# Moving filler matmuls between the two loops of the RWKV-7 preparation, and reordering ScalarE and VectorE there

**Profile.** One profiled execution on the slowest core, in us unless ns is written; L12 is line 12 of the kernel. 1 busy time (PEld: TensorE's weight loads), 2 busy tenths in 40 slices (PEclk: granted clock), 3 DMA queues, 4 the chain that ended last, 5 costly groups with the idle time before them and its releaser, 6 DMA issues.

```text
span 1557.2 us, 31383 instructions
## 1 busy us (share of the span) xinstructions
PE 1485.7 (95%) x12918; PEld 1150.2 (74%) x12918; DVE 837.0 (54%) x1657; ACT 420.0 (27%) x841; POOL 186.1 (12%) x246
## 2 busy tenths in 40 slices
PE   6999989999999999998999988999999999999997
PEld 4888468867766766876666756888788888888885
DVE  4554138734333436512777343677766666666663
ACT  3112173122222223312777552111311111111002
POOL 0000123423222313202200211000000000000000
PEclk9999999999999999999999999999999999999998
DMA  6222353321111036543400568242222222222321
GB/s 222 81 81 80 110 191 118 101 73 44 44 44 44 27 106 190 203 150 103 138 1 2 176 242 322 82 137 92 80 81 82 81 81 82 82 84 93 95 81 58
DMA packets 57898, 162.95 MB, mean 105 GB/s; under 512 B 7296, under 2 KB 20704, under 8 KB 56576
## 3 DMA queue, kind: packets, MB, share of 16 engines
q1 hardware_dynamic: 49184, 121.92, 24.8%
q0 software_dynamic: 7136, 35.73, 6.5%
q10 hardware_dynamic: 1440, 3.33, 0.6%
HBM read 142.96 MB, written 22.15 MB: 106 GB/s over the span
## 4 chain that ended last, share of the span: by engine, by line
PE 89%; ACT 2%; SPq 2%; issue 2%; DVE 2%; DMA 2%; ACTq 0%; DVEq 0%
PE acc L995 26%; PE acc L1117 14%; PE acc L1813 5%; PE acc L1841 5%; PE acc L1822 5%; PE acc L1866 3%; PE acc L1142 3%; PE acc L1080 2%; PE acc L1237 2%; PE acc L1578 2%; PE acc L1068 2%; PE acc L1602 2%; PE acc L1591 2%; PE acc L1251 1%; SPq L699 1%
## 5 line engine op out<-in xcount | busy, mean ns | idle before, releaser
L995 PE MATMUL acc<-sb_work,sb_ring 128*128 128x272 f32 x682 | 169.4, 392 | 0.0
L995 PEld LDWEIGHTS acc<-sb_work,sb_ring 128*128 128x128 f32 x682 | 129.6, 190 | 26.7
L2322 ACT ACTIVATE sb_omemT<-acc 128x272 f32<-128x272 f32 x74 | 29.3, 396 | 386.1 <-PE acc L1813 233.9
L995 PE MATMUL acc<-sb_work 128*128 128x272 f32 x530 | 133.0, 393 | 0.1
L995 PEld LDWEIGHTS acc<-sb_work 128*128 128x128 f32 x530 | 100.5, 190 | 21.5 <-issue 0.9
L1117 PE MATMUL acc<-sb_work,sb_ring 128*128 128x272 f32 x360 | 100.5, 408 | 0.7 <-issue 0.7
L1142 PE MATMUL acc<-sb_work,sb_ring 128*128 128x272 f32 x320 | 77.8, 395 | 1.8 <-ACT sb_work L2020 1.8
L1813 PE MATMUL acc<-sb_work,sb_ring 128*128 128x272 f32 x308 | 77.2, 393 | 1.0 <-issue 1.0
L1822 PE MATMUL acc<-sb_work,sb_ring 128*128 128x272 f32 x308 | 77.1, 392 | 0.0
L2570 DVE TENSOR_TENSOR sb_work<-acc,sb_cst 128x384 f32<-128x384 f32 (+1 forms) x41 | 22.6, 552 | 99.5 <-PE acc L1237 99.5
L1117 PEld LDWEIGHTS acc<-sb_work,sb_ring 128*128 128x128 f32 x360 | 63.7, 189 | 14.7 <-issue 1.6
(11 more groups left out here) (477 smaller groups left out, 2783.1 us busy)
## 6 DMA issues: line engine op xcount, KB each, us to landing
sb_ring<-w_stream SPq DMA_DIRECT2D x144, 512.0 KB, 3.5
sb_work<-pages SPq DMA_DIRECT2D x64, 192.0 KB, 4.0
branch_gates<-sb_work SPq DMA_DIRECT2D x24, 272.0 KB, 4.5
sb_work<-branch_gates POOLq DMA_DIRECT2D x8, 816.0 KB, 18.6
sb_ring<-w_stream SPq DMA_DIRECT2D x16, 384.0 KB, 3.1
sb_work<-mem_kT SPq DMA_DIRECT2D x8, 512.0 KB, 6.2
sb_work<-mem_v SPq DMA_DIRECT2D x8, 512.0 KB, 5.1
query_features<-sb_work SPq DMA_DIRECT2D x10, 272.0 KB, 4.5
```

The costliest lines, as they stand in the source:

```text
L995: mm = pe.matmul(out, w[:, q, :], x[q], start=q == 0, stop=q == n - 1)
```

**Old kernel.**

| | before |
|---|---|
| median of 3 runs | 1563.92 us |
| profiled execution | 1558.89 us, span 1557.2 us |
| TensorE matmuls busy | 1485.7 us, 95% |
| VectorE busy | 837.0 us, 54% |
| ScalarE busy | 420.0 us, 27% |
| GpSimd busy | 186.1 us, 12% |
| mean granted TensorE clock | 0.988 |
| chain that ended last, TensorE's share | 89% |

**Reference program.**

```python
def rwkv_prep(p, p_prev, mu, w0, w2, a0, a2, g2, k_k, k_a):
    ...
    w = (w0 + jnp.tanh(wd) @ w2).astype(jnp.float32)
    decay = jnp.exp(-jnp.exp(-jax.nn.softplus(-w) - 0.5))
    a = jax.nn.sigmoid(a0 + ad @ a2)
    g = jax.nn.sigmoid(gd) @ g2
    heads = lambda z: z.reshape(b, t, RWKV_HEADS, RWKV_HEAD_DIM)
    kk = heads((k * k_k).astype(jnp.float32))
    kk = kk / jnp.maximum(jnp.sqrt(jnp.sum(kk * kk, axis=-1, keepdims=True)), 1e-12)
    k = k * (1.0 + (a - 1.0) * k_a)
    return heads(r), heads(decay), heads(k), heads(v), kk, heads(a), g
```

**Change tried.** The numbers of filler steps are set anew, 206 in all as before: 60 instead of 28 up to the end of the low-rank loop, 146 instead of 178 behind it. ScalarE makes the square of a pair in that pair's turn; evicts two fillers between the logarithms; makes all six inverse norms ahead of the first exponentials; and makes each bonus factor with the exponentials of its pair. In the exponential loop it does all evictions of a pair behind the exponentials of the next. VectorE makes one scan ahead of the loop instead of two, takes the first pair's joins at its start, and has the other joins at other places of its order.

```diff
@@ -607,11 +607,11 @@
 
         plan(("lo", -1), 4)
         for i in range(PAIRS):
-            plan(("lo", i), 2)
-            plan(("kn", i), 2)
+            plan(("lo", i), 5 if i else 2)
+            plan(("kn", i), 5 if i else 4)
         for i in range(PAIRS):
-            plan(("ex", i), 28)
-        plan(("ex", PAIRS), 10)
+            plan(("ex", i), 21 if i else 32)
+        plan(("ex", PAIRS), 9)
         N_PREP = PLANNED[0]
         for c in range(NCH):
             for r, n in {0: 1, 2: 2, 3: 3, 4: 2, 5: 1, 6: 2, 7: 1, 8: 2, 9: 1, 10: 2, 11: 1, 12: 2, 13: 1, 14: 1}.items():
@@ -2020,63 +2020,42 @@
                     act.activation(fill_now[:, f % 2, half * HALF_T:(half + 1) * HALF_T], acc[3][:, half, 0:HALF_T],
                                    ACT.Copy, scale=fill_scale(f)).then_inc(fill_out, 1)
 
-            def k_square(i):
-                if i >= 2:
-                    act.wait_ge(kn_mm, i - 1)
-                act.activation(k_sq[:, i % 2, :], kT[:, i, :], ACT.Square, scale=v("kk", i)).then_inc(kn_sq, 1)
-
-            def bonus_factor(i):
-                if i >= 2:
-                    act.wait_ge(prep_done, i - 1)
-                act.activation(ka_a[:, i % 2, :], bT[:, i, :], ACT.Identity, scale=v("ka", i), bias=ka1[:, i:i + 1])
-
-            def exponentials(i):
-                act.wait_ge(ex_in, i + 1)
-                act.activation(e_up[:, i % 2, :], cums[:, i % 2, :], ACT.Exp, scale=-DECAY)
-                act.activation(e_dn[:, i % 2, :], cums[:, i % 2, :], ACT.Exp, scale=DECAY).then_inc(ex_out, 1)
-
-            def inverse_norm(i):
-                act.activation(k_norm[:, i, :], k_norm[:, i, :], ACT.Exp, scale=-0.5).then_inc(kn_inv, 1)
-
-            k_square(0)
             evict(("lo", -1))
             for i in range(PAIRS):
                 for x, (dst, bias) in enumerate(((zT, "w0"), (bT, "a0"))):
                     act.wait_ge(lo_mm, 2 * i + x + 1)
                     act.activation(h2(dst[:, i, :]), acc[x][:, :, 0:HALF_T], ACT.Sigmoid, bias=v(bias, i))\
                        .then_inc(lo_out, 1)
-                if i + 1 < PAIRS:
-                    k_square(i + 1)
+                if i >= 2:
+                    act.wait_ge(kn_mm, i - 1)
+                act.activation(k_sq[:, i % 2, :], kT[:, i, :], ACT.Square, scale=v("kk", i)).then_inc(kn_sq, 1)
                 act.activation(kkT[:, i, :], kT[:, i, :], ACT.Copy, scale=v("kk", i))
                 evict(("lo", i))
-                if i + 1 < PAIRS:
-                    evict(("kn", i))
-            act.wait_ge(lo_out, 2 * PAIRS)
-            bonus_factor(0)
-            bonus_factor(1)
+                evict(("kn", i))
+            act.wait_ge(kn_max, PAIRS)
             for i in range(PAIRS):
-                act.wait_ge(kn_max, i + 1)
                 ins = act.activation(k_norm[:, i, :], k_norm[:, i, :], ACT.Ln)
+                if i % 2 and i < PAIRS - 1:
+                    evict(("ex", 0), i // 2, i // 2 + 1)
             own(ins)
-            evict(("kn", PAIRS - 1))
-            evict(("ex", 0), 0, 1)
-            inverse_norm(0)
+            for i in range(PAIRS):
+                act.activation(k_norm[:, i, :], k_norm[:, i, :], ACT.Exp, scale=-0.5).then_inc(kn_inv, 1)
+            evict(("ex", 0), 2, 3)
             act.wait_ge(y_stored, 16)
+
+            def exponentials(i):
+                if i >= 2:
+                    act.wait_ge(prep_done, i - 1)
+                act.activation(ka_a[:, i % 2, :], bT[:, i, :], ACT.Identity, scale=v("ka", i), bias=ka1[:, i:i + 1])
+                act.wait_ge(ex_in, i + 1)
+                act.activation(e_up[:, i % 2, :], cums[:, i % 2, :], ACT.Exp, scale=-DECAY)
+                act.activation(e_dn[:, i % 2, :], cums[:, i % 2, :], ACT.Exp, scale=DECAY).then_inc(ex_out, 1)
+
             exponentials(0)
-            evict(("ex", 0), 1, 2)
-            inverse_norm(1)
-            evict(("ex", 0), 2, 3)
-            for i in range(2, PAIRS):
-                inverse_norm(i)
-            exponentials(1)
-            evict(("ex", 0), 3)
-            for i in range(1, PAIRS):
-                if i < PAIRS - 1:
-                    bonus_factor(i + 1)
-                evict(("ex", i), 0, 1)
+            for i in range(PAIRS):
                 if i < PAIRS - 1:
                     exponentials(i + 1)
-                evict(("ex", i), 1)
+                evict(("ex", i), 0 if i else 3)
             evict(("ex", PAIRS))
 
 
@@ -2502,33 +2481,34 @@
                    .then_inc(ex_in, 1)
 
             cumulate(0)
-            cumulate(1)
             for i in range(PAIRS):
                 up, down, ka_i = e_up[:, i % 2, :], e_dn[:, i % 2, :], ka_a[:, i % 2, :]
-                if 0 < i < PAIRS - 1:
+                if i < PAIRS - 1:
                     cumulate(i + 1)
+                if i == 0:
+                    join_fill(("ex", 0))
                 dve.wait_ge(kn_inv, i + 1)
                 own(dve.tensor_tensor(kkT[:, i, :], kkT[:, i, :], k_norm[:, i, :], ALU.mult))
                 dve.wait_ge(ex_out, i + 1)
                 own(dve.tensor_tensor(kT[:, i, :], ka_i, kT[:, i, :], ALU.mult))
                 dve.scalar_tensor_tensor(rk_r[:, i % 2, :], rT[:, i, :], v("rk", i), kT[:, i, :], ALU.mult, ALU.mult)\
                    .then_inc(bo_in, 1)
-                if i == 0:
+                own(dve.tensor_tensor(bT[:, i, :], bT[:, i, :], kkT[:, i, :], ALU.mult))
+                if i:
                     join_fill(("ex", i), 0, 1)
-                own(dve.tensor_tensor(bT[:, i, :], bT[:, i, :], kkT[:, i, :], ALU.mult))
                 dve.wait_ge(bo_in, i + 1)
                 dve.tensor_tensor(bT[:, i, :], bT[:, i, :], down, ALU.mult)
+                dve.tensor_tensor(kT[:, i, :], kT[:, i, :], down, ALU.mult)
+                dve.tensor_tensor(rT[:, i, :], rT[:, i, :], up, ALU.mult)
                 if i:
-                    join_fill(("ex", i), 0, 1)
-                dve.tensor_tensor(kT[:, i, :], kT[:, i, :], down, ALU.mult)
-                join_fill(("ex", i), 1, 2)
-                dve.tensor_tensor(rT[:, i, :], rT[:, i, :], up, ALU.mult)
+                    join_fill(("ex", i), 1, 2)
                 dve.tensor_copy(pend[:, i, 0:NCH], up[:, C - 1:TP:C])
                 dve.tensor_copy(pend[:, i, NCH:], up[:, TP + NQ - 1:T:NQ])
                 own(dve.scalar_tensor_tensor(zT[:, i, 1:T], kkT[:, i, 1:T], -1.0, up[:, 0:T - 1], ALU.mult, ALU.mult))
-                join_fill(("ex", i), 2)
                 dve.tensor_scalar(zT[:, i, 0:TP:C], kkT[:, i, 0:TP:C], -1.0, None, ALU.mult)
                 dve.tensor_scalar(zT[:, i, TP:T:NQ], kkT[:, i, TP:T:NQ], -1.0, None, ALU.mult)
+                if i:
+                    join_fill(("ex", i), 2)
                 dve.wait_ge(bo_mm, i + 1)
                 dve.tensor_tensor(h2(bonusT[:, i, :]), acc[2][:, :, 0:HALF_T], h2(vT[:, i, :]), ALU.mult)\
                    .then_inc(bo_out, 1)
```

**Effect.** Change in run time: +1.3%.

| | before | after |
|---|---|---|
| median | 1561.64 us (4 runs; 1563.92 us of the first three) | 1582.12 us (4 runs, 1579.85 to 1586.28) |
| ratio to before, 95% interval | | 1.0133 [1.0099, 1.0166] |
| profiled execution's span | 1557.2 us | 1584.2 us |
| TensorE / VectorE / ScalarE / GpSimd busy | 1485.7 / 837.0 / 420.0 / 186.1 us | 1494.1 / 831.1 / 419.5 / 181.9 us |
| preparation: first low-rank matmul to first transposes behind it | 117.9 us | 137.4 us |

What follows compares the result with a forecast made beforehand. The prediction took TensorE to set the pace in the preparation before, and VectorE to become the limit in pairs 1 to 5 after. Terms of -5.8 + 7 + 5 us gave about +6 us: 1570 us, range 1562 to 1578.

Steps and rivals of the forecast that it cites:

- a pause of 5.8 us given back: RWKV preparation: TensorE's 3.91 us wait for an eviction behind six logarithms, plus 1.92 us of slow matmuls, would go.
- 7 us for VectorE's becoming the limit in pairs 1 to 5: Second stage: VectorE needs 12.4 us in pairs 1 to 4, 10.5 in pair 5; 60 us where TensorE has 53.
- 5 us of waiting at pair 1's start: Second stage of the preparation: about 5 us of waiting at pair 1's start, added to the 60 us of pairs 1 to 5.
- the moved steps would run in the low-rank loop at their full price: Low-rank loop: thirty-two of the 206 filler steps move there, where TensorE is busy anyway, so nothing else is removed.
- both engines would wait for each other: Second stage: evictions behind exponentials that need VectorE's next scan, and earlier joins, make both engines wait for each other.
- put the joins earlier in VectorE's order: Second stage: joins stand earlier in VectorE's order, given as one reason for mutual waits; no size of its own.
- The strongest way to the other side: VectorE collides less with GpSimd's sums, keeps to 10.5 us a pair, 5.8 us stay gained: 1558 us; faster 0.04.
- clock loss behind pauses: Clock loss after each pause could make the kernel slower than a nearly unreachable gain over 0.5% suggests; no size given.

**Why the prediction was wrong.**

The forecast was 1570 us (1562 to 1578), 6 us above the 1563.92 us of the first runs, from three terms: a pause of 5.8 us given back, 7 us for VectorE's becoming the limit in pairs 1 to 5, and 5 us of waiting at pair 1's start. The kernel became 1.33% slower, 20.5 us in the medians.

The main cause of the measured outcome is that fillers are no longer taken out of their banks in step with their phases. A take-out is ScalarE's eviction or VectorE's join. With 21 steps a pair no longer holds one unit of seven phases, so finished phases wait in their bank for a take-out that stands late in the next pair's turn, TensorE pauses, and VectorE then waits for the head sum that TensorE runs behind the fillers. Pairs 1 to 5 have 35 steps (16.0 us) less than before and still took 70.3 us against 68.75. With nothing but the joins and three evictions moved to where their phases are done, same steps and same operations, they took 56.4 us, the preparation 123.6 us instead of 137.4, and the kernel 1563.9 us, 0.22% above the kernel before instead of 1.33%. So 13.8 of the 19.5 us that the preparation lost are shown to come from late take-outs. The other 5.7 us were not taken apart by a run: TensorE's waits in that version sum to 9.6 us, 4.3 us in the kernel before.

Point by point:

- That the pause at the start of the second loop would go was right. Before, TensorE waited 3.91 us there and then took 5.59 us for sixteen matmuls; after, sixteen matmuls in that place took 3.83 us without a wait. Up to TensorE's head sum of pair 0 the change gave back 4.8 us of the 5.8 forecast; a new wait of 0.9 us in the first low-rank pair, for a square now made in the pair's own turn, had no term.
- That the moved steps would run in the low-rank loop at their full price was right: TensorE was busy 39.1 of 40.0 us there.
- The step that failed is the price of pairs 1 to 5, forecast as 60 us (12.4 us a pair, the last 10.5) because VectorE would be the limit there. It took the work of one engine as the length of a pair, treated 21 steps as less of the same work, and had no term for phases that shift against the pair. Measured were 12.5, 12.3, 15.1, 17.5 and 12.8 us, with VectorE busy for only 8.1 to 11.5 us in each: it waited 6.9 and 6.6 us for TensorE's head sum in pairs 3 and 4, so it wasn't the limit there. By TensorE's own head sums, pairs 1 to 5 took 76.9 us, 24.2 us more than the 52.7 us of its work in them at the price of before. The forecast had 12 us for this (7 + 5); about 8.3 us of it lie at pair 1's start and 15.9 us, not 7, in the rest.
- The forecast did say that both engines would wait for each other, but priced that only at the start of pair 1, as 5 us. Measured were 6.47 us, and about 1.9 us more for sixteen matmuls behind it. It also put the joins earlier in VectorE's order. Only the first of a pair stands earlier, by one product; the others stand later, and TensorE waited for joins that came too late.
- The strongest way to the other side was VectorE at 10.5 us a pair because it meets GpSimd's sums less often. Its premise came true: VectorE's work in pairs 1 to 5 fell from 57.0 to 48.9 us, 9.8 us a pair in the mean. The gain that should follow did not, since the waits made the pairs longer than the work of either engine.
- The forecast also left open what clock loss behind pauses would cost and gave it no term. Slow matmuls behind pauses cost 6.3 us in the preparation, 1.8 us before; no run holds this apart from the pauses themselves.
- With all take-outs in time the preparation was 5.7 us longer than before, close to the 6 us forecast. That is in part chance: pairs 1 to 5 took 56.4 us there, not 60, only two of them needed VectorE's 12.4 us without a wait, and the kernel was 2.5 us slower in the medians, not 6.

Moving one join at a time gave little: with the first joins of pairs 3 and 4 moved, pair 3 fell from 15.1 to 12.3 us, but pair 4 only from 17.5 to 16.0 us, since a pause of 4.34 us for the second join replaced that for the first. Neither half of the change explains the whole. The new numbers on the old order made the preparation 26.8 us longer than before, the new order on the old numbers 14.4 us, both together 19.5 us: the new order softens what the new numbers cost.

That a unit out of step with the pair is harmful in itself would say too much. A kernel with 21 steps in a pair and the phases in step (a quarter of the fillers of pairs 1 to 5 left out, the order of before) took 65.2 us for these pairs, more than the 56.4 us of the version out of step but with all take-outs in time. Besides the order, what differs is that GpSimd makes its sums in every pair there. In the kernel with all take-outs in time, pairs with GpSimd's sums took 12.3 to 12.8 us and those without 8.8 and 10.2 us. So two things are shown: late take-outs cost about 14 us here, and where GpSimd works VectorE can need some 12.4 us (two pairs without any wait took 12.4 and 12.3 us), which 21 steps of 10.5 us don't cover. A run that takes GpSimd's sums away from these pairs was not made, so the price of the collisions by itself rests on the traces.

The preparation's 19.5 us are those of one profiled execution of each kernel, whose spans lie 27.0 us apart. Against the 20.5 us of the medians the rest is below the spread of the runs (1579.85 to 1586.28 us after). The 9.6 us that the profiled execution lost behind the preparation stay open.

**What to carry to other kernels.**

When filler work is spread between steps of a dependent chain, its length must be chosen together with the places at which the other engines take it out: mark for each phase the turn in which its eviction or join stands, and look for phases that finish one turn and are taken out in the next. A new length may be fine for every engine's sum of work and still make a loop in which each engine waits for the other; idle time on both engines in the same pair is the sign. If one take-out is moved, expect the pause at the next one, and move all of a turn before judging.

**What the runs showed of the hardware.**

GpSimd's sums slow VectorE, and not in its long products alone. In pair 0 after the change (the timeline of all engines), while GpSimd added weights:

```profile
252.08 1.63 POOL L804 TENSOR_TENSOR sb_ring<-sb_ring 128x512 f32<-128x512 f32 x1
252.51 1.78 DVE L2501 TENSOR_TENSOR sb_work<-sb_work 128x544 f32<-128x544 f32 x1
...
255.93 1.22 DVE L2505 COPY sb_cst<-sb_work 128x8 f32<-128x8 f32 x1
257.06 0.16 DVE L2506 COPY sb_cst<-sb_work 128x8 f32<-128x8 f32 x1
```

A copy of eight columns took 1.22 us, and the next such copy 0.16 us as GpSimd's last sum ended; a product of 0.72 us took 1.78 us; GpSimd's sums, 1.27 us alone, took 1.63 to 1.82 us. Joins, which read one operand from PSUM, kept 0.43 us in such a stretch: in the kernel before one ran so at 249.31 us, within a GpSimd sum of 1.75 us.

The Trainium skill, page "SBUF — State Buffer", section "SBUF: two separate sides", says that VectorE and GpSimd share a pair of ports as "an exclusive lock, not a bandwidth split": a VectorE operation with two inputs in SBUF, or a GpSimd operation that reads SBUF, holds it for the whole instruction if it starts first. The trace agrees for the products (0.72 us alone, 1.67 to 1.79 us beside GpSimd's sums), and in the kernel before for one that started first: a product at 300.46 us kept 0.72 us, and GpSimd's sum that began at 300.66 us took 1.65 us.

The granted clock didn't follow the length of a single pause. After a pause of 2.28 us eight matmuls took 3.23 us, at a granted clock of 0.62 in the mean, in the run with the first take-outs of pairs 1, 3 and 4 moved; after a pause of the same length and at the same place they took 2.07 us at 1.00, the upper level of 2.4 GHz, in the run with all of them in time.
